# Spreading cache copies, chaining first loads and moving element-wise work in an eight-core decoder layer

### What is the reference?

```python
# x: (8, 2048, 1024) prompt rows and (32, 1, 1024) sample rows
x += 0.5 * (silu(h @ w_gate) * (h @ w_up)) @ w_down      # h = rmsnorm(x); D_FF = 2816
z = rmsnorm(x) @ w_in                                    # q, k, v, HGRN2 inputs, memory queries, gates
# A: dilated sliding-window attention, 3 groups (window, dilation) = (128,1), (512,4), (2048,16), 4 heads of 128
# B: HGRN2, chunk of 64 rows, state S (128 x 128) per head:
S1 = exp(b_end) * S0 + einsum('sk,sv->kv', k * exp(b_end - b), v)
o  = A @ v + (q * exp(b)) @ S0
# C: cross attention to 256 memory rows
x += merge_branches(att, rmsnorm(o_hg), o_mem, gates) @ w_out
x += 0.5 * swiglu(rmsnorm(x)); y = rmsnorm(x)
# further outputs: keys and values of the prompt's last windows, the states, and for each sample
# the window caches moved up by one row: kk = concat([k_buf, k_new]); return kk[:, S:], vv[:, S:]
```

### What was edited?

The cache copies are no longer taken up by `pace` as it goes: `pace` only notes marks, and at the end `spread` ties all 48 copies, in equal steps of estimated TensorE time from 150 us to 60 us before the end, to the nearest marks. The first loads depend on one another: weight tile 1 and x tile 1 wait for a part of x tile 0, and so on; x tiles 3 to 5 are loaded after weight tile 4's products. The first three norms all take the form with sums on TensorE. Additions, products, squares and copies lose GpSimd as an alternative. `kt` becomes two evacuations, each multiplied by a column that is one on 64 partitions and zero on the others, and the state update then takes all 128 partitions. The scheduler's costs are altered, and an engine that idles may be set back to the time at which an operation became ready.

```diff
@@ -128,12 +130,14 @@
-        p.occ = 75 + 0.833 * p.n
+        p.occ = (165 if p.ap else 80) + 0.833 * p.n
...
+        elif p.kind == "scalar_tensor_tensor":
+            p.occ = 125 + 1.04 * p.n
@@ -147,7 +151,8 @@
-    DMA_RATE = 185.0
+    RATE_HW = 258.0
+    RATE_SW = 320.0
@@ -212,6 +217,12 @@
 
+    def after(self, i, eng, fn, writes, lane):
+        rec = self._add({eng: fn}, (), writes, lane, 0.0)
+        rec["preds"] = rec["preds"] | {i}
+        rec["prio"] = self.all[i]["prio"] + 1.0
+        return rec
+
     def begin(self, name):
@@ -281,9 +292,13 @@
+        free_t = {e: 0.0 for e in COMPUTE}
+
...
+                if clock[e] > ready[i]:
+                    clock[e] = max(free_t[e], ready[i])
@@ -406,18 +421,21 @@
-                issue = 1000.0 if e == POOL else 60.0
+                issue = 550.0 if e == POOL else 60.0
...
-                    fin = start + 12000.0
+                    s_ = max(pipe[0], start + issue)
+                    pipe[0] = s_ + c.nbytes / self.RATE_HW
+                    fin = pipe[0] + 8000.0
...
-                    pipe[0] = s_ + c.nbytes / self.DMA_RATE
+                    pipe[0] = s_ + c.nbytes / (self.RATE_SW if e == POOL else self.RATE_HW)
...
+            free_t[e] = clock[e]
...
@@ -716,9 +734,9 @@
-    def wload(src, ncols, lead=45000.0):
+    def wload(src, ncols, lead=45000.0, after=()):
...
-        P.dma(POOL, lambda e: e.dma_start(out=b.t[:, 0:ncols], in_=src), writes=[b.d], lane="w", lead=lead)
+        P.dma(POOL, lambda e: e.dma_start(out=b.t[:, 0:ncols], in_=src), reads=list(after), writes=[b.d], lane="w", lead=lead)
@@ -733,15 +751,22 @@
                     r_ += m_
-    bulk_state = [80000.0]
-
-    def pace(dep, gap):
-        if bulk and P.tpe >= bulk_state[0]:
-            bulk_state[0] = P.tpe + gap
-            s_, d_ = bulk.pop()
-            dd = Dep()
-            P.dma(SP, lambda e: e.dma_start(out=d_, in_=s_), reads=[dep], writes=[dd], lane="bulk")
-            outs.append(dd)
+    marks = []
+
+    def pace(dep):
+        marks.append(dep.w)
+
+    def spread(a, z):
+        pts = sorted((P.all[i]["prio"], i) for i in marks)
+        for k, (s_, d_) in enumerate(bulk):
+            want = a + (z - a) * k / len(bulk)
+            i = min(pts, key=lambda x: abs(x[0] - want))[1]
+            bulk_one(i, s_, d_)
+
+    def bulk_one(i, s_, d_):
+        dd = Dep()
+        P.after(i, SP, lambda e: e.dma_start(out=d_, in_=s_), [dd], "bulk")
+        outs.append(dd)
 
@@ -775,7 +800,7 @@
-            tt(lambda: a.t[:, 0:n], lambda: a.t[:, 0:n], lambda: q.t[:, 0:n], ALU.add, [q.d, a.d], [a.d], engs=(DVE, POOL))
+            tt(lambda: a.t[:, 0:n], lambda: a.t[:, 0:n], lambda: q.t[:, 0:n], ALU.add, [q.d, a.d], [a.d], engs=(DVE,))
@@ -795,17 +820,20 @@
         else:
-            s = SumSq(n, (ACT, DVE, POOL))
+            s = SumSq(n)
             for c in range(8):
...
         for j in range(NJ):
-            wb = wload(w_gu[f][j], 2048)
+            wb = w_first[j] if f == 0 and half == 0 and j < len(w_first) else wload(w_gu[f][j], 2048)
+            if f == 0 and half == 0 and j == 5:
+                for ti in HALF[1]:
+                    load_x(ti, 1, [dact[0][j - 1]])
             for si, ti in enumerate(HALF[half]):
                 gate_up_one(wb, j, si, ti, TOFF[ti] - HOFF[half], dact)
-            pace(dact[0][j], 33000.0)
+            pace(dact[0][j])
 
...
@@ -894,24 +922,32 @@
     P.op(DVE, lambda e: e.memset(ones_f[:, :], 1.0), writes=[dof])
-
-    def load_x(ti, parts):
+    for k_ in range(2):
+        P.op(DVE, lambda e, k_=k_: e.memset(vc[64 * k_:64 * k_ + 64, 16 + k_:17 + k_], 1.0), writes=[dvc])
+        P.op(DVE, lambda e, k_=k_: e.memset(vc[64 - 64 * k_:128 - 64 * k_, 16 + k_:17 + k_], 0.0), writes=[dvc])
+
+    def load_x(ti, parts, after):
         w = 8 // parts
...
                                                  in_=x_in[ti, :, q * w * n:(q + 1) * w * n]),
-                  writes=dx[ti][q * w:(q + 1) * w], lane="in", lead=200000.0 - ti)
-
-    load_x(0, 4)
-    P.dma(ACT, lambda e: e.dma_start(out=vec[:, :], in_=vec_in[:, :]), writes=[dvec], lane="a", lead=200000.0)
-    load_x(1, 2)
-    load_x(2, 2)
-    for ti in range(3, 6):
-        load_x(ti, 1)
-    norm_first(0, True)
-    norm_first(1, False)
-    norm_first(2, False)
+                  reads=after, writes=dx[ti][q * w:(q + 1) * w], lane="in", lead=200000.0 - ti)
+
+    P.dma(ACT, lambda e: e.dma_start(out=vec[:, :], in_=vec_in[:, :]), writes=[dvec], lane="a", lead=300000.0)
+    warm = Dep()
+    P.op(ACT, lambda e: e.activation(out=vc[:, 15:16], in_=onec, func=AF.Ln), reads=[dvc], writes=[warm], lead=300000.0)
+    load_x(0, 4, [])
+    w_first = [wload(w_gu[0][0], 2048)]
+    w_first.append(wload(w_gu[0][1], 2048, after=[dx[0][5]]))
+    load_x(1, 2, [dx[0][5]])
+    w_first.append(wload(w_gu[0][2], 2048, after=[dx[1][3]]))
+    load_x(2, 2, [dx[1][3]])
+    w_first.append(wload(w_gu[0][3], 2048, after=[dx[1][7]]))
+    w_first.append(wload(w_gu[0][4], 2048, after=[dx[2][3]]))
+    w_first.append(wload(w_gu[0][5], 2048, after=[dx[2][7]]))
+    for ti in range(3):
+        norm_first(ti, True)
     P.op(DVE, lambda e: e.tensor_tensor(out=lb, in0=l1, in1=l0, op=ALU.subtract), reads=[dvec], writes=[dvc])
...
@@ -1027,7 +1063,7 @@
-                evac(ov, lambda sb=sb, m=m: sb.t[:, 0:m].rearrange("p (i r) -> p r i", r=dil), [sb.d], [dst.d], engs=(ACT, DVE, POOL))
+                evac(ov, lambda sb=sb, m=m: sb.t[:, 0:m].rearrange("p (i r) -> p r i", r=dil), [sb.d], [dst.d], engs=(ACT, DVE))
...
@@ -1125,15 +1161,15 @@
-        tt(lambda: ns.t, lambda: o1.t, lambda: b1.t, ALU.add, [o1.d, b1.d], [ns.d], engs=(DVE, POOL))
-        tt(nsn, nsn, v16n, ALU.add, [ns.d] + P16.ds, [ns.d], engs=(DVE, POOL))
+        tt(lambda: ns.t, lambda: o1.t, lambda: b1.t, ALU.add, [o1.d, b1.d], [ns.d], engs=(DVE,))
+        tt(nsn, nsn, v16n, ALU.add, [ns.d] + P16.ds, [ns.d], engs=(DVE,))
...
-            tt(lambda: n2.t, lambda: o4.t, lambda: b4.t, ALU.add, [o4.d, b4.d], [n2.d], engs=(DVE, POOL))
-            tt(n4, n4, lambda: nat4(n2.t), ALU.add, [ns.d, n2.d], [ns.d], engs=(DVE, POOL))
+            tt(lambda: n2.t, lambda: o4.t, lambda: b4.t, ALU.add, [o4.d, b4.d], [n2.d], engs=(DVE,))
+            tt(n4, n4, lambda: nat4(n2.t), ALU.add, [ns.d, n2.d], [ns.d], engs=(DVE,))
...
-            tt(n4, n4, lambda: nat4(o4.t), ALU.add, [ns.d, o4.d], [ns.d], engs=(DVE, POOL))
+            tt(n4, n4, lambda: nat4(o4.t), ALU.add, [ns.d, o4.d], [ns.d], engs=(DVE,))
...
@@ -1240,8 +1276,8 @@
-        tt(lambda: lq(), lambda: sg(), lambda: lq(), ALU.subtract, [sg.d, lq.d], [lq.d], engs=(DVE, POOL))
-        tt(lambda: lf(), lambda: sg(), lambda: lf(), ALU.add, [sg.d, lf.d], [lf.d], engs=(DVE, POOL))
+        tt(lambda: lq(), lambda: sg(), lambda: lq(), ALU.subtract, [sg.d, lq.d], [lq.d], engs=(DVE,))
+        tt(lambda: lf(), lambda: sg(), lambda: lf(), ALU.add, [sg.d, lf.d], [lf.d], engs=(DVE,))
@@ -1257,8 +1293,9 @@
-        kt = s1.new()
-        evac(lambda: kt.t, lambda: tv(0, 512), [tp.d], [kt.d])
+        kts = [s1.new(), s1.new()]
+        for k in range(2):
+            kt_evac(kts[k], vc[:, 16 + k:17 + k], tv, tp)
@@ -1273,10 +1310,10 @@
-            base = odd * 64
+            kt = kts[odd]
...
-                mm(lambda p=p, su=su: su.t[:, p * 128:(p + 1) * 128], lambda p=p, base=base: kt.t[base:base + 64, p * 128:(p + 1) * 128],
-                   lambda p=p, base=base: vt.t[base:base + 64, p * 128:(p + 1) * 128], p == 0, True, [kt.d, vt.d], [su.d])
+                mm(lambda p=p, su=su: su.t[:, p * 128:(p + 1) * 128], lambda p=p, kt=kt: kt.t[:, p * 128:(p + 1) * 128],
+                   lambda p=p: vt.t[:, p * 128:(p + 1) * 128], p == 0, True, [kt.d, vt.d], [su.d])
@@ -1291,9 +1328,14 @@
-                evac(sv, S, [dS[h]], [nb.d], engs=(ACT, POOL))
+                evac(sv, S, [dS[h]], [nb.d], engs=(ACT, DVE))
...
+
+    def kt_evac(kt, m, tv, tp):
+        P.flex({ACT: lambda e: e.activation(out=kt.t, in_=tv(0, 512), func=AF.Copy, scale=m),
+                DVE: lambda e: e.tensor_scalar(out=kt.t, in0=tv(0, 512), scalar1=m, scalar2=None, op0=ALU.mult)},
+               reads=[tp.d, dvc], writes=[kt.d])
...
@@ -1537,11 +1579,7 @@
-    while bulk:
-        s_, d_ = bulk.pop()
-        dd = Dep()
-        P.dma(SP, lambda e, s_=s_, d_=d_: e.dma_start(out=d_, in_=s_), writes=[dd], lane="bulk", lead=400000.0)
-        outs.append(dd)
+    spread(150000.0, P.tpe - 60000.0)
```

More of the change, by code:

```diff
@@ L89, in __init__ @@
         self.bf = False
+        self.ap = False
     def __getattr__(self, name):
@@ L110, in call @@
                 self.func = k.get("func")
+                self.ap = any(not isinstance(k.get(x), (int, float, type(None))) for x in ("bias", "scale"))
                 aps = [out] + [k[x] for x in ("in_", "in0", "in1", "data0", "data1") if x in k]
@@ L624, in build_nc @@
     vec = nc.alloc_sbuf_tensor("vec", [128, 64], F32)
-    vc = nc.alloc_sbuf_tensor("vc", [128, 16], F32)
```

(21 more changed lines are left out.)

### What does the profiler show before the change?

One profiled execution on the slowest core, in us unless ns is written; L12 is line 12 of the kernel. 1 busy time (PEld: TensorE's weight loads), 2 busy tenths in 40 slices (PEclk: granted clock), 3 DMA queues, 4 the chain that ended last, 5 costly groups with the idle time before them and its releaser, 6 DMA issues.

```text
span 1909.6 us, 36812 instructions; the slowest of 8 cores (1903.3 to 1909.6 us)
## 1 busy us (share of the span) xinstructions
PE 1786.5 (94%) x13795; PEld 1197.2 (63%) x13795; DVE 798.8 (42%) x1544; ACT 667.4 (35%) x1365; POOL 255.1 (13%) x362
## 2 busy tenths in 40 slices
PE   3749999999999989989989989999999999999997
PEld 1426666666657656666666666666666666666665
DVE  4202365222254364464464464466455222432224
ACT  3201222211135665656566552242233111232112
POOL 2000130000011131131131130011011000000000
PEclk9969999999999999989999989999999999999999
DMA  9998686666864324224052256456555666486632
GB/s 243 174 159 144 115 153 137 117 117 121 151 133 95 60 53 83 39 44 86 19 96 58 56 120 134 95 119 151 100 93 112 109 107 127 90 173 118 117 65 89
DMA packets 61805, 208.78 MB, mean 109 GB/s; under 512 B 7744, under 2 KB 29760, under 8 KB 59712
## 3 DMA queue, kind: packets, MB, share of 16 engines
q0 software_dynamic: 27648, 113.26, 37.2%
q1 hardware_dynamic: 33840, 93.14, 18.9%
q10 hardware_dynamic: 144, 0.03, 0.0%
HBM read 289.42 MB, written 74.22 MB: 190 GB/s over the span
## 4 chain that ended last, share of the span: by engine, by line
PE 82%; DVE 5%; DMA 4%; ACT 4%; issue 2%; another core or an unknown queue 1%; POOL 1%; SPq 0%; DVEq 0%; ACTq 0%; POOLq 0%
PE ps L685 81%; DMA wr<-w_gu 2%; DMA xr<-x_in 2%; DVE xr L704 2%; ACT fw L689 1%; DVE ht L708 1%; POOL fw L704 1%; ACT xr L689 1%; DVE fw L1241 1%; DVE fw L704 1%; DVE xr L708 1%; ACT fw L691 1%; ACT xr L691 0%; ACT fw L1239 0%
## 5 line engine op out<-in xcount | busy, mean ns | idle before, releaser
L685 PE MATMUL ps<-ht,wr 128*128 128x342 bf16 (+6 forms) x6912 | 1145.3, 314 | 48.8 <-DMA wr<-w_gu 40.2
L685 PEld LDWEIGHTS ps<-ht,wr 128*128 128x128 bf16 x6912 | 660.9, 98 | 399.6 <-issue 59.6
L689 ACT ACTIVATE fw<-ps 128x342 f32<-128x342 f32 (+3 forms) x472 | 223.0, 476 | 688.8 <-PE ps L685 685.0
L685 PE MATMUL ps<-ar,wr 128*128 128x342 bf16 (+2 forms) x2652 | 406.2, 308 | 0.7 <-DVE fw L704 0.7
L704 DVE TENSOR_TENSOR ar<-ps,fw 128x342 bf16<-128x342 f32 (+3 forms) x288 | 150.6, 527 | 478.4 <-PE ps L685 462.7
L685 PEld LDWEIGHTS ps<-ar,wr 128*128 128x128 bf16 x2652 | 258.7, 98 | 126.5 <-issue 1.0
L685 PE MATMUL ps<-wr,ht 128*128 128x128 bf16 x2080 | 203.8, 221 | 0.0
L713 ACT ACTIVATE fw<-xr 128x342 f32<-128x342 f32 (+3 forms) x168 | 80.3, 488 | 308.1 <-DVE xr L708 246.6
L685 PEld LDWEIGHTS ps<-wr,ht 128*128 128x128 bf16 x2080 | 154.7, 114 | 25.2 <-issue 0.4
L685 PE MATMUL ps<-xr 128*128 128x128 bf16 (+4 forms) x1236 | 151.9, 240 | 17.2 <-DVE xr L704 9.8
L704 DVE TENSOR_TENSOR fw<-fw 128x342 f32<-128x342 f32 (+5 forms) x208 | 124.0, 598 | 76.0 <-ACT fw L713 63.6
(11 more groups left out here) (121 smaller groups left out, 894.1 us busy)
## 6 DMA issues: line engine op xcount, KB each, us to landing
wr<-w_gu POOLq DMA_DIRECT2D x88, 512.0 KB, 7.1
wr<-w_dn POOLq DMA_DIRECT2D x30, 704.0 KB, 8.3
wr<-w_mg POOLq DMA_DIRECT2D x16, 768.0 KB, 7.9
wr<-w_qkv POOLq DMA_DIRECT2D x12, 768.0 KB, 9.3
wr<-w_mg POOLq DMA_DIRECT2D x16, 384.0 KB, 8.0
xd_scratch<-xr SPq DMA_DIRECT2D x32, 171.0 KB, 6.6
xr<-xd_scratch SPq DMA_DIRECT2D x4, 1368.0 KB, 11.8
y_out<-xr SPq DMA_DIRECT2D x16, 342.0 KB, 4.3
```

What stands on the lines that cost most here:

```text
L685: P.op(PE, lambda e: e.matmul(o(), lhsT=l(), rhs=r(), start=start, stop=stop, skip_group_check=True), reads=rd, writes=wr)
L689: P.op(ACT, lambda e: e.activation(out=o(), in_=i(), func=func, scale=scale), reads=rd, writes=wr, lead=lead)
```

### What were the times without the change?

| what | value |
|---|---|
| median, three runs | 1935.72 us (1911.51 to 2212.3) |
| the profiled execution | 1911.17 us, span 1909.6 us |
| granted TensorE clock, cores | 0.975 to 0.980 |
| PE (TensorE matmul) busy | 1786.5 us, 94% |
| DVE (VectorE), ACT (ScalarE), POOL (GpSimd) busy | 42%, 35%, 13% |
| HBM traffic of the core's DMA engines | 208.78 MB, mean 109 GB/s |
| w_gu load (512 KB), median landing, whole run | 7.1 us (88 loads) |
| first x parts (342 KB), median landing, first 160 us | 8.2 us (4 loads) |

### What did the forecast say?

The prediction took the kernel to be bound by TensorE, 94% busy, losing mostly in the first 150 us. Sum: 1911 - 47 (copies) - 7 (first loads), mixer at zero, = 1857 us, range 1832 to 1884.

### What happened to the run time?

The edit saved 5.7% of the run time.

The changed kernel is faster: the ratio of its time to the time before is 0.943, with a 95% interval of 0.934 to 0.951. Its undisturbed executions took 1808.1 and 1809.9 us, where those before took 1910.8 to 1935.7 us; the median of all four executions is 1833.6 us, because in two of them the cores of one die ran at a lower clock. The profiled execution took 1809.9 us, with a span of 1808.3 us against 1909.6 us.

The account below looks back on a forecast made before the run.

Parts of the forecast that it names:

- The copies: First 150 us: moving the cache copies to 150 us and later brings nearly all of 47 us lost back.
- The first loads: From 25 to 50 us: second and third x tile landing sooner gives another 5 to 10 us.
- The state update: Mixer: 128-row state matmuls stream as many columns as before; mixer as a whole put at zero, plus or minus 8 us.
- GpSimd's element-wise work: Mixer: it goes to VectorE, about half busy there; mixer as a whole put at zero, plus or minus 8 us.
- The price of the copies in the mixer: Later stretches: about 10 MB of copies added, for which the mixer has room.
- The strongest way to the other side: Chained loads too late before 90 us, VectorE delays mixer by 15 us: near 1895 us; within 2% had 0.11.

### Why was the prediction right about the start and wrong about the mixer?

**The main cause** of the gain is that the cache copies left the start of the kernel. With the copies spread as the only change, the first products were 46 us ahead of the kernel before. All the parts together put them 58 us ahead, and 60 us by the end of the first FFN, of 101 us in all.

**The copies, forecast to give back 47 us: right.** The forecast compared the 195 matmuls done between 75 and 150 us with the pace of 174 per 25 us just before. The run that did nothing but spread the copies gained 46 us there. Counting finished work against the pace of a full stretch had included the idle time and the lowered clock (0.7) at once.

**The first loads, forecast at 5 to 10 us: right in kind, a little small.** What the whole change gained at the start beyond the copies is 58 - 46 = 12 us, and 14 us by the end of the first FFN; undoing the chain alone cost 11 us at the start and 13 us in all. From 25 to 50 us the changed kernel ran 122 matmuls against 61 before.

**The state update, forecast at nothing because "The 128-row state matmuls stream as many columns as before": wrong, and the larger part of the miss.** Here columns alone did not price a matmul that uses a different number of partitions than its neighbours. A narrow one (64 rows) starts 0.15 us after a wide neighbour of 128 columns and the next wide one 0.16 us after it, where 128-row neighbours stand 0.056 us apart; 108 such changes there and back make about 22 us. Putting the narrow ones back alone cost 25 us of span (29 us of time, 1838.3 us), all of it in the mixer, and some 7 of the 25 us go with the granted clock, which was at its lower level (0.50) for 27 us instead of 13 there (means of the eight cores; what lowered it is open). The trace of before already showed the narrow ones' price: they kept TensorE busy for 0.20 us each, with no idle time, and wide ones of the same columns for 0.10 us. A view of waits cannot show it, because the loss counts as busy.

**GpSimd's element-wise work, forecast as a load moved to VectorE that neither costs nor gives anything: wrong.** Putting it back alone cost 21 us (1830.7 us): TensorE waited for 36 instead of 24 us in the mixer, and its clock was at the lower level for 29 instead of 13 us (means of the eight cores). VectorE did not get fuller by what it took over, for its own products became faster: 419 ns instead of 665 ns for the product with the mask in the mixer; within the kernel before it was 417 ns beside an idle GpSimd and 835 ns beside a working one. In the mixer before, VectorE lost about 32 x 0.246 + 16 x 0.263 + 50 x 0.215 + 21 x 0.366 = 31 us that way (counts and differences of the four kinds of products), nearly what GpSimd's 65 operations of these kinds now cost it, 38 us at the new speeds. And each of those 65 results comes after 0.4 to 0.7 us instead of 1.3 to 1.6 us. The forecast asked how busy VectorE was, and not why its product took 665 ns.

**The price of the copies in the mixer, forecast as nothing because the mixer has room: wrong, but small.** The forecast counted about 10 MB of copies; the 20 that the kernel before issues with the first loads have 14.6 MB. With the copies spread as the only change, the mixer became about 10 us longer on the slowest core; with only the copies put back into the start of the changed kernel, it became 10 us shorter. With the copies spread alone, the 10 us are two gaps of TensorE, 5.3 us in all, each of which ends just after a packet of instructions has landed, and the lower clock behind them. That TensorE had run out of instructions and that the copies held up their loading fits this, but is not shown.

**The sum.** Forecast: 47 + 7 + 0 = 54 us, 1857 us, range down to 1832 us. Measured: 46 + 14 + 40 = 100 us, about 1809 us. The 40 us of the mixer, which the forecast had put at plus or minus 8 us, are the miss; undone together, the narrow matmuls and GpSimd's work cost 49 us of span, up to 4 us of which may belong to another chip, and the copies in the mixer took back about 10. The strongest way to the other side did not happen: the chained loads were in time (175 matmuls in each 25 us from 50 us on), and VectorE did not delay the mixer under its new load.

### What carries over to other kernels?

Price a starved stretch by finished work against the pace of a full stretch, and keep transfers that nothing waits for out of the first loads' way; chain those loads only once the other traffic is gone, since with the copies still there the chained start was 25 us slower than the unchained one: its second x tile could have gone out at 12 us and went out behind the copies at 80 us. Look at the start-to-start distance of matmuls around a change of the number of partitions: filling the idle rows with zeros cost one more evacuation for each tile and saved about 0.2 us for each change of rows and back. Transfers spread over a full stretch still have a price: look there for gaps of TensorE without a releaser, and on every core. Before work is shared with GpSimd, compare the duration of the same VectorE instruction with and without GpSimd running.

### What did the runs show of the hardware?

- A single 64-partition matmul among 128-partition ones costs TensorE about 0.2 us more than a 128-partition one of the same 128 columns (starts 0.15 and 0.16 us apart instead of 0.056), shown as busy time; its weight load started 0.01 us before the matmul itself.
- VectorE products of two SBUF operands took 416 to 688 ns with GpSimd doing none of that work and 665 to 1054 ns with GpSimd doing the same kind of work. Within one kernel, the product with the mask took 417 ns beside no GpSimd operation and 835 ns beside one; a product with one operand in PSUM took 685 ns either way.
- All 51 gaps of TensorE of over 0.8 us that no wait explains, up to 6.5 us long, ended 0.9 to 1.8 us after a 16 KB packet had landed on an instruction queue; a cache copy was under way at 41 of them.
- With the copies put back beside the chained loads, TensorE stood still for 85.8 us; meanwhile the granted clock was 0.50, that is its lower level of 1.2 GHz out of 2.4, and 0.66 over the 25 us in which work came back; in the next 25 us it was 1.00.
